# First loads and the last stage's first operands of an encoder layer, put in another order

## What was changed

At the start, SP issues c, b_ada and the mixing gain, then x's first block; eight small loads follow under one semaphore (rope_in, waited for to 128), and x's second block waits for the second part of w_in. GpSimd issues all four blocks of w_ada at once, the third and fourth into the places of KT and Vaug, and then w_in in five parts (columns 0:784, 784:1296, 2320:2832, 1296:1808, 1808:2320). The squares of x's second block, its norm and its turns move behind tile 0's work. In attention's last steps SP issues the first four blocks of w_gate and w_up and x's tiles 2 and 3 (T = 497), and GpSimd the eleven parts of w_down (from T = 498), into places that the mLSTM has left (hid and wdT change places in SBUF for that); VectorE computes the first residual in the last step ahead of the output copies. The store of output 30, and the scalings of outputs 30 and 31 on GpSimd, come after attention; GpSimd's four norms stand ahead of the scalings.

```diff
...
 const_pool = sem("const_pool")
+mask_in = sem("mask_in")
...
     wa = [raw[i][:].rearrange("p a b -> p (a b)")[:, 0:4096].rearrange("p (k n) -> p k n", k=8) for i in range(2)]
+    wa += [KT[:].rearrange("p (k n) -> p k n", k=8), Vaug[:].rearrange("p c g d -> p (c g d)").rearrange("p (k n) -> p k n", k=8)]
     QC, FMC, VMC = 0, 784, 2320
-    wa_in, win_in, x_in = sems("wa_in", 2), sems("win_in", 4), sems("x_in", 4)
+    wa_in, win_in, x_in = sems("wa_in", 4), sems("win_in", 5), sems("x_in", 4)
...
         sp.dma_start(out=cTt[:], in_=cT_d).then_inc(c_in, 16)
+        sp.dma_start(out=badaT[:], in_=bada_d).then_inc(const_sp, 16)
+        sp.dma_start(out=gmixT[:], in_=gmix_d).then_inc(const_sp, 16)
         load_x(0)
-        sp.dma_start(out=gmixT[:], in_=gmix_d).then_inc(const_sp, 16)
-        sp.dma_start(out=gffnT[:], in_=gffn_d).then_inc(const_sp, 16)
-        sp.dma_start(out=badaT[:], in_=bada_d).then_inc(const_sp, 16)
-        sp.dma_start(out=convw[:], in_=convw_d).then_inc(const_sp, 16)
-        sp.dma_start(out=convb[:], in_=convb_d).then_inc(const_sp, 16)
...
         load_trig(0)
-        load_trig(1)
...
         sp.dma_start(out=mng[:], in_=mng_d).then_inc(rope_in, 16)
+        sp.dma_start(out=gffnT[:], in_=gffn_d).then_inc(rope_in, 16)
+        sp.dma_start(out=convw[:], in_=convw_d).then_inc(rope_in, 16)
+        sp.dma_start(out=convb[:], in_=convb_d).then_inc(rope_in, 16)
+        sp.wait_ge(win_in[1], 16)
         load_x(1)
+        load_trig(1)
...
         pool.dma_start(out=ident[:], in_=ident_d).then_inc(const_pool, 16)
-        for n in range(2):
+        for n in range(4):
             pool.dma_start(out=wa[n], in_=wada_d[n]).then_inc(wa_in[n], 16)
-        pool.dma_start(out=win[:, :, 0:784], in_=win_d[:, :, 0:784]).then_inc(win_in[0], 16)
+        for i, (c0, c1) in enumerate(((0, 784), (784, 1296), (2320, 2832), (1296, 1808), (1808, 2320))):
+            pool.dma_start(out=win[:, :, c0:c1], in_=win_d[:, :, c0:c1]).then_inc(win_in[i], 16)
...
         x_rstd(0)
-        for n in range(2, 4):
-            pool.wait_ge(ada_row, n - 1)
-            pool.dma_start(out=wa[n % 2], in_=wada_d[n]).then_inc(wa_in[n % 2], 16)
-        for i, (c0, c1) in enumerate(((784, 1808), (2320, 2832), (1808, 2320))):
-            pool.dma_start(out=win[:, :, c0:c1], in_=win_d[:, :, c0:c1]).then_inc(win_in[i + 1], 16)
-        pool.dma_start(out=masku[:], in_=triu_d).then_inc(const_pool, 16)
-        pool.dma_start(out=maskl[:], in_=tril_d).then_inc(const_pool, 16)
-        x_rstd(1)
-        pool.wait_ge(rope_in, 80)
+        pool.dma_start(out=masku[:], in_=triu_d).then_inc(mask_in, 16)
+        pool.dma_start(out=maskl[:], in_=tril_d).then_inc(mask_in, 16)
+        pool.wait_ge(rope_in, 128)
...
                     pool.memset(now[:, :, 514:516], 0.0).then_inc(pool_edge, 1)
+            if p == 0:
+                x_rstd(1)
...
         for n in range(4):
-            pe.wait_ge(wa_in[n % 2], 16 * (n // 2 + 1))
+            if n == 2:
+                for u in range(4):
+                    turn_x(0, u)
+            pe.wait_ge(wa_in[n], 16)
...
                 pe.wait_ge(ada_mod, n)
-            pe_ada_row(n, wa[n % 2], ps[4])
+            pe_ada_row(n, wa[n], ps[4])
...
         pe.wait_ge(ada_mod, 4)
-        for u in range(4):
-            turn_x(0, u)
...
                 if ti < 2:
+                    if p == 1:
+                        pe.wait_ge(win_in[3], 16)
...
                     turn_qk(p - 2)
-                if tb + 1 < NB:
-                    turn_x(tb + 1, ti)
+                if tb + 1 < NB and (tb or ti):
+                    turn_x(tb + 1, ti if tb else ti - 1)
...
                     if tb == 0:
-                        pe.wait_ge(win_in[3], 16)
+                        pe.wait_ge(win_in[4], 16)
...
                         feature(tb, f)
+                    if tb == 0:
+                        turn_x(1, 3)
...
-        for tt in range(8):
+        for tt in range(4):
             square(tt)
-        act.wait_ge(const_sp, 80)
+        act.wait_ge(rope_in, 128)
...
                         conv(8 * (tb - 1) + f)
+                if p == 0:
+                    for i2 in range(4):
+                        square(4 + i2)
                 if tb + 2 < NB:
-                    for i2 in ((), (0,), (1, 2), (3,))[ti]:
+                    for i2 in (((), (0,), (1, 2), (3,)) if tb else ((), (), (0, 1), (2, 3)))[ti]:
...
-        dve.wait_ge(const_sp, 80)
+        dve.wait_ge(const_sp, 32)
...
             turned_x(0, u)
-        dve.wait_ge(rope_in, 80)
+        dve.wait_ge(rope_in, 128)
...
             r0 = 9 * p
-            if ti == 0 and tb + 1 < NB:
+            if (ti == 0 and tb or p == 1) and tb + 1 < NB:
...
                 values(p)
-            if tb + 1 < NB:
-                turned_x(tb + 1, ti)
+            if tb + 1 < NB and (tb or ti):
+                turned_x(tb + 1, ti if tb else ti - 1)
+            if p == 3:
+                turned_x(1, 3)
...
     dve_fin, pool_hq, pe_yt, dve_y4 = (sem(n) for n in ("dve_fin", "pool_hq", "pe_yt", "dve_y4"))
-    mb_in, g1_in, fng_in, x5_in = sem("mb_in"), sem("g1_in"), sem("fng_in"), sems("x5_in", 2)
+    mb_in, g1_in, fng_in, x5_in = sem("mb_in"), sem("g1_in"), sem("fng_in"), sems("x5_in", 4)
...
                 spread_rec(T // 16 - 1)
-            if T >= 16 and T % 16 == 15:
+            if T >= 16 and T % 16 == 15 and T < NS - 1:
...
                 sp.dma_start(out=mb[:], in_=mixv[:, :, 0:512]).then_inc(mb_in, 16)
+            if T == 497:
+                sp.wait_ge(wcast, 16 * 44)
+                wait_M_left(sp)
+                for n in range(4):
+                    load_w(n)
+                for tt in range(2, 4):
+                    load_x5(tt)
...
         for T in range(T0, NS):
-            if T >= 16 and T % 16 == 14:
+            if T >= 16 and T % 16 == 14 and T < NS - 16:
                 scale_y(T // 16 - 1)
+            if T == 498:
+                pool.wait_ge(wcast, 16 * 44)
+                wait_M_left(pool)
+            if 498 <= T < 509:
+                load_wd(T - 498)
...
-        pe.wait_ge(const_pool, 48)
+        pe.wait_ge(mask_in, 32)
...
         for T in range(NS):
+            if T == NS - 1:
+                wait_M_left(dve)
+                residual1(0)
...
     p5 = p2.enter_context(ExitStack())
-    wdT = sb(p5, "wdT", [128, NJ, 1024], BF16)
+    hid = sb(p5, "hid", [128, NJ, 512], BF16)
...
     x1 = sb(p5, "x1", [128, 2, 4, 1024], F32)
-    hid = sb(p5, "hid", [128, NJ, 512], BF16)
+    wdT = sb(p5, "wdT", [128, NJ, 1024], BF16)
...
     ss3 = sb(p5, "ss35", [128, NT], F32)
-    xt = [xt5[:, i * 1024:(i + 1) * 1024] for i in range(2)]
+    xt = [xt5[:, i * 1024:(i + 1) * 1024] for i in range(2)] + [x1[:, 1, i, :] for i in range(2, 4)]
...
-    def wait_A_left(eng):
-        eng.wait_ge(pe_den, NS)
+    def wait_M_left(eng):
...
...
+    def x_slot(tt):
+        return tt if tt < 4 else tt % 2
+    def x_at(tt):
+        return xt[x_slot(tt)]
+    def load_x5(tt):
+        if tt >= 4:
+            sp.wait_ge(dve_r1, 3 * (tt - (2 if tt >= 6 else 4)) + 3)
+        sp.dma_start(out=x_at(tt), in_=x_d[tt * 128:(tt + 1) * 128, :]).then_inc(x5_in[x_slot(tt)], 16)
+    def load_wd(q):
+        pool.dma_start(out=wdT[:, q * 2:q * 2 + 2, :], in_=wd_d[:, q * 2:q * 2 + 2, :]).then_inc(wd_in, 16)
+    def load_w(n):
+        j = n % NJ
+        if n >= 4:
+            sp.wait_ge(pe_g, n - 3)
+        sp.dma_start(out=wgt[n % 4][:], in_=wg_s[j * 128:(j + 1) * 128, :]).then_inc(wg_in[n % 4], 16)
+        if n >= 4:
+            sp.wait_ge(pe_u, n - 3)
+        sp.dma_start(out=wut[n % 4][:], in_=wu_s[j * 128:(j + 1) * 128, :]).then_inc(wu_in[n % 4], 16)
     def sp_stage5():
-        def load_w(n):
-            j = n % NJ
-            if n >= 4:
-                sp.wait_ge(pe_g, n - 3)
-            sp.dma_start(out=wgt[n % 4][:], in_=wg_s[j * 128:(j + 1) * 128, :]).then_inc(wg_in[n % 4], 16)
-            if n >= 4:
-                sp.wait_ge(pe_u, n - 3)
-            sp.dma_start(out=wut[n % 4][:], in_=wu_s[j * 128:(j + 1) * 128, :]).then_inc(wu_in[n % 4], 16)
...
-        def load_x5(tt):
-            sp.wait_ge(dve_r1, 3 * (tt - 2) + 3)
-            sp.dma_start(out=xt[tt % 2][:], in_=x_d[tt * 128:(tt + 1) * 128, :]).then_inc(x5_in[tt % 2], 16)
-        wait_A_left(sp)
-        for n in range(2):
-            load_w(n)
-        for tt in range(2, 4):
-            load_x5(tt)
-        for n in range(2, 4):
-            load_w(n)
+        store_y(30)
...
-        wait_A_left(pool)
-        for q in range(11):
-            pool.dma_start(out=wdT[:, q * 2:q * 2 + 2, :], in_=wd_d[:, q * 2:q * 2 + 2, :]).then_inc(wd_in, 16)
-            if 1 <= q < 5:
-                rstd5(q - 1)
+        for tt in range(4):
+            rstd5(tt)
+        scale_y(30)
...
+    def residual1(tt):
+        xb, ti = (tt // 4) % 2, tt % 4
+        if tt == 0:
+            dve.wait_ge(g1_in, 16)
+        for hf_ in range(2):
```

(21 more changed lines are left out.)

## The program it belongs to

```
mod = silu(c) @ w_ada + b_ada;  sh1, sc1, g1, sh2, sc2, g2 = split(mod, 6)
h = rms_norm(x, norm_mix_g) * (1 + sc1) + sh1
q_a, k_a, v_a, qk_m, v_m, o_m, gates = split(h @ w_in)
y_attn = attention(rope(rms_norm(q_a)), rope(rms_norm(k_a)), v_a)   # 8 heads of 64, 2 kv heads, softmax over 4096
y_mem = bidirectional_mlstm(silu(conv5(qk_m)), v_m, gates) ... * sigmoid(o_m)   # 4 heads of 128
x = x + g1 * (concat(y_attn, y_mem) @ w_out)
h = rms_norm(x, norm_ffn_g) * (1 + sc2) + sh2
x = x + g2 * ((silu(h @ w_gate) * (h @ w_up)) @ w_down)   # hidden width 2816
return rms_norm(x, final_norm_g)
```

## The kernel as it stood

| what | before |
|---|---|
| median of 3 runs | 2583.03 us |
| profiled execution, its own time | 2587.61 us |
| span of its slowest core (core 7) | 2586.0 us (others 2569.7 to 2582.0) |
| busy share of the span, TensorE / ScalarE / VectorE | 93% / 53% / 40% |
| first projection matmul of tile 0 | starts at 67.13 us |
| first value matmul of tile 0 | starts at 85.89 us |
| features 4 to 7 of tile 1 | start at 93.61 us |
| VectorE's work on tile 1's q and k | starts at 94.42 us |
| x's second block issued, in SP's queue | from 36.89 us |
| TensorE busy, 1480 to 1510 / 1510 to 1540 / 1540 to 1570 us | 25.98 / 11.95 / 21.66 us |
| granted clock, the same three stretches | 1.00 / 0.60 / 0.89 |
| last value matmuls of attention | start at 1494.27 us |
| 48 matmuls of output projections 1 to 3 | 1495.97 us, over 10.52 us |
| last output's reciprocals to rec_s, rec_s to rb: transfers in the chain of waits | 8.81 us, 8.93 us |

### One profiled run, no edit

The page is one execution under the profiler, slowest core; times in us unless marked ns, Lnnn a source line. Parts: engine busy times, 40 slices in busy tenths (PEclk is TensorE's granted clock), DMA queues, the critical chain, the costliest instruction groups (busy, mean ns, idle before and its releaser), DMA issues.

```text
span 2586.0 us, 45350 instructions; the slowest of 8 cores (2569.7 to 2586.0 us)
## 1 busy us (share of the span) xinstructions
PE 2412.7 (93%) x14870; PEld 1022.8 (40%) x14870; DVE 1045.1 (40%) x1957; ACT 1372.7 (53%) x1739; POOL 484.9 (19%) x754
## 2 busy tenths in 40 slices
PE   3799999899999999989999959999999999999996
PEld 1354444322333333333333224444444444444443
DVE  1666665211255555555444321514142424242422
ACT  1244554699999999989999921212121212121210
POOL 1223332101233342333322110101010101010100
PEclk8899999999999999999999989999999999999998
DMA  9443341413564563444332175252526252625251
GB/s 188 93 113 76 90 103 43 115 32 59 77 108 85 96 93 85 61 99 91 68 67 43 28 145 179 82 171 89 172 88 173 88 173 87 174 86 174 86 146 41
DMA packets 153475, 262.87 MB, mean 102 GB/s; under 512 B 32480, under 2 KB 66528, under 8 KB 152032
## 3 DMA queue, kind: packets, MB, share of 16 engines
q1 hardware_dynamic: 135296, 205.30, 30.1%
q0 software_dynamic: 17952, 54.67, 12.0%
HBM read 251.21 MB, written 58.11 MB: 120 GB/s over the span
## 4 chain that ended last, share of the span: by engine, by line
PE 62%; ACT 23%; issue 6%; DMA 5%; DVE 2%; ACTq 1%; SPq 0%; POOL 0%; DVEq 0%; POOLq 0%
ACT s_PT L1070 22%; PE psall L1392 12%; PE psall L1416 12%; PE psall L1422 11%; PE psall L367 5%; PE psall L909 4%; PE psall L1371 4%; PE psall L925 3%; PE psall L385 2%; PE psall L374 2%; PE psall L937 2%; DMA s_win<-w_in 2%; PE psall L398 2%; DMA s_convb<-convbT 1%; PE psall L403 1%
## 5 line engine op out<-in xcount | busy, mean ns | idle before, releaser
L1070 ACT ACTIVATE s_PT<-psall 128x1024 bf16<-128x1024 f32 x1024 | 959.7, 1050 | 34.9 <-PE psall L909 26.2
L909 PE MATMUL psall<-s_q_t,s_KT 64*128 64x512 bf16 x2048 | 401.5, 384 | 51.5 <-ACT s_PT L1070 31.4
L1468 ACT ACTIVATE s_sg<-psall 128x512 f32<-128x512 f32 x176 | 104.9, 596 | 479.3 <-PE psall L1416 479.3
L1416 PE MATMUL psall<-s_KT,s_wgt 128*128 128x512 bf16 x1408 | 336.0, 382 | 10.9 <-DMA s_wgt<-wg_s 8.3
L1422 PE MATMUL psall<-s_KT,s_wut 128*128 128x512 bf16 x1408 | 333.5, 380 | 0.0
L925 PE MATMUL psall<-s_PT,s_Vaug 128*64 128x512 bf16 x2048 | 319.4, 392 | 1.4 <-DVE s_Osb L1106 0.5
L1392 PE MATMUL psall<-s_wdT,s_hid 128*128 128x512 bf16 x1408 | 309.8, 379 | 0.9 <-DVE s_hid L1537 0.9
L1537 DVE TENSOR_TENSOR s_hid<-s_sg,psall 128x512 bf16<-128x512 f32 x176 | 120.9, 687 | 465.9 <-PE psall L1422 465.9
L909 PEld LDWEIGHTS psall<-s_q_t,s_KT 64*128 64x128 bf16 x2048 | 115.3, 92 | 368.3 <-issue 346.0
L1416 PEld LDWEIGHTS psall<-s_KT,s_wgt 128*128 128x128 bf16 x1408 | 138.2, 98 | 179.2 <-issue 15.0
L937 PE MATMUL psall<-s_PT,s_ones_b 128*32 128x512 bf16 x2048 | 205.4, 390 | 3.2 <-issue 3.2
(11 more groups left out here) (172 smaller groups left out, 2539.9 us busy)
## 6 DMA issues: line engine op xcount, KB each, us to landing
s_wgt<-wg_s SPq DMA_DIRECT2D x176, 256.0 KB, 2.7
s_wut<-wu_s SPq DMA_DIRECT2D x176, 256.0 KB, 2.7
s_xt<-x SPq DMA_DIRECT2D x64, 512.0 KB, 8.4
s_xt<-w_ada POOLq DMA_DIRECT2D x32, 256.0 KB, 6.0
s_rb<-rec_s SPq DMA_DIRECT2D x64, 128.0 KB, 3.1
s_QK<-qk_s SPq DMA_DIRECT2D x32, 256.0 KB, 8.3
s_mb<-mix_s SPq DMA_DIRECT2D x8, 1024.0 KB, 7.5
out<-s_Osb POOLq DMA_DIRECT2D x16, 512.0 KB, 3.0
```

Source lines behind the costliest of these rows:

```text
L909: mm = pe.matmul(ps[2 * sl + e][:, :], KT[hp:hp + 64, kt * 128:(kt + 1) * 128], q_t[qb % 2][hp:hp + 64, pr, :], start=True, stop=True)
L1070: act.activation(out=PT[g % 6][:], in_=psall[:, sl * 1024:(sl + 1) * 1024], func=AF.Exp, scale=0.125).then_inc(act_exp, 1)
L1416: mm = pe.matmul(bg[:, :], wgt[n % 4][:, k * 128:(k + 1) * 128], h2T[:, k, :], start=(k == 0), stop=(k == 7))
L1468: act.activation(out=sg[n % 2][:], in_=ps[2 * (j % 2)][:, :], func=AF.Silu).then_inc(act_sg, 1)
```

## A guess before measuring

Transfers were taken to bind up to 85.89 us; 11 us at the start plus 22 us in the passage made 33 us off 2583, of which 31 were taken: 2552 us, range 2541 to 2568.

## Timing with the edit

Faster: a run takes 0.94% less time than it did.

The changed kernel took 2558.7 us (median of three runs, 2557.3 to 2561.1) where the kernel before took 2583.8 us: a ratio of 0.9906, 95% interval 0.9885 to 0.9926, or 24 to 25 us less. In the profiled executions the slowest core went from 2586.0 to 2555.7 us, 30.3 us; of which a part is a stretch of attention that varies, as told with the experiments.

A forecast was written before the change was run, and what follows sets the result against it.

The forecast's parts named there:

- the passage from attention to the last stage: From attention's end into the feed-forward: shorter waits for x and gate weights were to save 22 us in all.
- The passage's second half: After the feed-forward's begin: the 8.34 us wait for the fifth gate block goes, with 1 or 2 us of half-clock matmuls.
- The passage's first half: Attention's end to the feed-forward: with x and weights fetched during attention, it ends near 1517 us, 13 to 14 us less.
- The start: First loads reordered: second tile's features about 15 us earlier, but x's second block normalised only near 83 us; 11 us counted.
- The transfer estimate for the second tile's features: At the kernel's beginning: 8.95 MB or 57.6 us and 5.1 MB or 18.8 us, so features at about 78 us.
- The feared side: x's second block after 95 us blocks VectorE, w_down transfers slow the denominators' exchange: 2597 us; chance of slower 0.03.

## Looking back

### Why the prediction was right, and where its sizes were off

The kernel became faster by 24 to 25 us (ratio 0.9906, interval 0.9885 to 0.9926). The forecast was 31 us, from 33 us counted.

**The main cause** is the passage from attention to the last stage. With the fetches in attention's last steps, the norms ahead of the scalings and the first residual ahead of the copies, and the start as before, the kernel took 2565.3 us against 2582.2 (ratio 0.9933): about 17 of the 24 us. What went were two waits of TensorE: 14.73 us for a normed tile, of which the longest wait left is 2.9 us, and 8.34 us for the fifth block of gate weights, of which nothing is left (slowest cores). With the order of the first loads alone the kernel took 2575.4 us (ratio 0.9976), 6 to 7 us. The ratios' product is 0.9909, so the two add up within the intervals. How the 17 us divide over fetches, norms and residual was not run.

**The passage's second half was right.** The forecast said that the wait of 8.34 us for the fifth gate block, and 1 or 2 us of matmuls at half clock behind it, would go. From the first gate matmul to the first down matmul the cores' median went from 90.7 to 81.8 us, 8.9 us less, and no wait for gate weights is left. The last reciprocals' exchange met nearly empty queues: their store to rec_s landed after 1.4 us, not 8.8, and the fifth gate block was issued 6.6 us after the first gate matmul, where before it was 19.8 us (slowest cores).

**The passage's first half was mis-sized.** The forecast was 13 to 14 us less until the first gate matmul; measured were 7.7 us (36.8 to 29.1 from the last exponential), 6.4 us with the passage alone. The step that failed: with x and the weights fetched during attention, three projections, one residual and one norm were to end the way, which took it that x's third and fourth tiles would be there. But GpSimd waits in those steps only until the mLSTM has left its buffers and issued w_down's eleven loads from 1452.8 us, while SyncE was held by the denominators' exchange until 1462.7 us and issued x at 1468.7; x's tiles took 24.3 to 29.5 us to land, and VectorE's third residual waited 3.9 us for one. With w_down held back until x had landed, they took 8.4 to 9.3 us, and the gate matmul came after 24.8 us, 12.0 less than before and near the forecast. Holding it back gave 1.3 us of this back later. The rest, 1 to 2 us, is near the 1.1 us by which TensorE waits longer for the output copies behind the first residual (0.8 us before, 1.9 after); the forecast named this without a number, and no run took it alone.

**The start was mis-sized: 11 us forecast, 6 to 7 measured.** The mechanism was named rightly: the wait for input weights went (first value matmul 83.6 to 75.5 us, cores' median), and x's second block, normalised near 83 us by the forecast and from 84.6 to 87.4 us in the slowest core, caps the gain, since VectorE takes it ahead of the second tile. The forecast set 83 us against 94.42 us, the begin of VectorE's work on the second tile in the slowest core alone. That work now begins at 87.3 us in the slowest core, 7.1 us sooner; the median core began it at 89.2 and now at 85.5 us, 3.7 us sooner. (The transfer estimate for the second tile's features, 57.6 + 18.8 = 76.4 us, was given as 78; they began at 81.7 us in the slowest core and waited for no transfer.) Two things were not seen. The lateness of the second block's norm is not its transfer: its squares, at 78.1 us, follow ScalarE's copies of the first tile's features with no wait. And from its norm on VectorE works without a pause to 115 us, so TensorE, 8 us ahead at tile 3, waits 7.1 us for the second tile's scaled q (4.7 us before) and is 4.9 us ahead at block 1 and 4.3 us at attention's first exponential. With 6.6 us of VectorE's work (the convolution's diagonals) moved out of this stretch and nothing else changed, that wait fell to 0.6 us and attention began some 6 us sooner (489.0 to 482.8 us). That shows VectorE, not transfers, as the bound of the start after the change; the forecast had said that transfers bind, which was true of the kernel before. Read from the traces, start and passage add up to 21 us (attention begins 4.3 us sooner, the passage's halves give 7.7 and 8.9), so some 3 us of the timed gain have no place in them; the interval of 19 to 30 us holds both.

**adaLN gained only 2.7 us,** 62.2 to 59.5 us, though all of its blocks were requested at once. x's fourth tile came at 38.9 instead of 25.8 us because x was issued behind two small loads (b_ada and the mixing gain) and w_ada's first blocks, and VectorE has x's norm ahead of adaLN's second row. With x issued first again the tile came at 25.9 us, but the small loads came only at 38.5 us and adaLN ended 1.1 us sooner. The order of issue chose what was late, not when both were there.

**The feared side** (x's block after 95 us, a slower exchange of denominators, 2597 us) did not come: the block was normalised by 87.4 us in every core, and the changed kernel had no wait for the fifth gate block.

### What to carry to other kernels

When a load's wait is removed, look at who is next on the in-order engine behind it: here 8 us won by TensorE were cut to 5 by VectorE's queue, and moving 6.6 us of work that nobody needed yet let attention begin 6 us sooner (2 to 4 us in the timed runs, not clear of noise). When several engines prefetch, the one with the fewest waits issues first, whatever the program's step numbers say; put what is needed last behind a real wait, on the landing of what is needed first. And take a term from the median of the cores as well as from the slowest one, and check a difference of two profiles for stretches that vary from execution to execution.

### What the runs showed of the hardware

Issuing x 0.9 us earlier or later decided 13 us of landing (fourth tile at 25.9 or 38.9 us). With x issued at 2.44 us, behind two small loads and just behind w_ada's first blocks, its four tiles of 512 KB were squared at 15.8, 24.2, 31.7 and 39.6 us, the first two in step with w_ada's blocks of 1 MB (first used at 15.7 and 24.1 us). In the first 45 us 1299 packets with 5.14 MB went through GpSimd's queue and 1573 with 2.60 MB through SyncE's: neither queue went ahead of the other, whatever was needed first. The Trainium skill ("DMA: Bandwidth & Descriptors", Queues, rings and completion order) says that each DMA engine goes round-robin between the queues it has work for, packet by packet; these landings and counts agree.

Attention's exponentials 608 to 640, of 1024, took between 30.9 and 42.2 us, by core and execution, where 30.5 us is the pace of the steps around them. The stretch follows the store of the modulation's two rows (4.0 KB each), which took 17.1 and 21.8 us to land in the changed kernel's slowest core; in core 0 of the kernel before, TensorE stood 8.66 us there with nothing to wait for in the profile:

```profile
1106.45 0.61 PE L937 MATMUL psall<-s_PT,s_ones_b 128*32 128x512 bf16 x2 [8.66 <-issue]
```

Between 1085 and 1110 us 2426 of that core's 2798 packets were under 512 B. That the small packets hold up the engines is only argued: no run took the store away, and the same store alone does not set the length. In the changed kernel the two rows landed by 21.8 us in core 3 and by 20.0 us in core 6, and the stretch took 35.1 us in one and 31.0 us in the other.
